# Three later RMS norms of a hybrid diffusion backbone: from a ones-matrix sum per tile to pair sums, token columns and a spread by a scaled identity

## Chip, cores and metric

One core of one Trainium2 chip runs the kernel. The metric is the device time of one execution in microseconds (us), the median of three runs.

## What is computed

The reference is a backbone of two layers over 256 latent tokens and 256 context tokens of width 1024, all float32. Each layer normalises twice, once before its mixer and once before its channel mixer:

```python
def rmsnorm(x, g):
    xf = x.astype(jnp.float32)
    y = xf * lax.rsqrt(jnp.mean(xf * xf, axis=-1, keepdims=True) + EPS)
    return (y * g.astype(jnp.float32)).astype(x.dtype)
...
xn = modulate(rmsnorm(h, norm1_g[layer]), sh1, sc1)      # x * (1 + scale) + shift
h = h + g1 * mixer(xn)                                   # w_in, convolution and attention, w_out
xn2 = modulate(rmsnorm(h, norm2_g[layer]), sh2, sc2)
h = h + g2 * channel_mixer(layer, xn2)                   # layer 0: SwiGLU; layer 1: 2 of 8 experts
```

The shifts, scales and gates come from a matrix product of the conditioning vector with w_ada (six groups of 1024 a layer). In layer 1 only the latent tokens go on after the attention.

## The kernel before

**Layout.** The residual stream h lies with channels on partitions: 8 tiles (KT) of 128 channels, 512 tokens wide (256 from layer 1's output projection on). Weights come in chunks of 2048 columns. SyncE's queue loads a chunk into raw, ScalarE copies it to wh in a rounded float32 type (`split_hi`, L275), VectorE subtracts to get the rest wl (`split_lo`, L281), and TensorE makes three products for each tile, wh·xh, wh·xl and wl·xh (L308 to L310). The activations xh and xl are split likewise. Each of raw, wh and wl has two slots. `gemm_chunk` runs a chunk when all its inputs stand; `gemm_first` runs a stage's first chunk channel tile by channel tile, each as soon as its xl is written.

**The norms.** They have the keys (layer, norm). (0, 0) is at the start and is not changed. The other three are these:

- (0, 1), between layer 0's output projection and its feed-forward. The projection has four chunks (OUT_CH) of two h tiles each. For a chunk VectorE adds the gated product to h (L1899), and ScalarE squares the tiles into tmp (L541, `norm_sq`).
- (1, 0), after the second half of the feed-forward's down projection, whose eight results lie in the eight PSUM banks. VectorE adds them to h (L1952). Behind the norm TensorE sums the modulation rows of layer 1 (`mod_rows`, L457), eight float32 products.
- (1, 1), behind layer 1's output projection and ahead of the router, 256 tokens wide. Here TensorE also turns h round (`residual_pe`, L1026, L1031), ScalarE copies it out (L1038), and both then go on to the router (L996, L1017), whose result decides which tokens each expert's weights meet.

In each of the three, `norm_pe` multiplies a matrix of ones with each tile of squares (L580), so that bank 7 (bank 0 for (1, 0)) holds the sum over channels on all 128 partitions. ScalarE takes the root (L561), VectorE the reciprocal (L586) of 512 or 256 elements, and then VectorE scales h (L601), ScalarE adds the shift and rounds (L573, xh), and VectorE writes the rest (L606, xl).

**Order of the work.** Each engine's instructions are written out by hand in one order, and semaphores join them. On VectorE the loop over the output projection's chunks is `split_lo` of the chunk after, then a wait for the products of this chunk, then h. On TensorE it is the products of chunk j, then `norm_pe` of the two tiles of chunk j - 1. Behind (0, 1) TensorE runs `layer_1_strips` (L437), 32 float32 products for the modulation of layer 1, before `gemm_first` of the feed-forward. ScalarE's order behind a norm is: the last xh, the copy of a modulation row (`mod_row_act`), then `split_hi` of the second chunk.

Of the kernel before, what the change touches and what calls it, by code (L numbers as in the profile page):

```python
# [11 lines left out]
ALU = mybir.AluOpType  # L12
# [3 lines left out]
P = 128  # L16
# [106 lines left out]
def hybrid_backbone(nc, x, c, ctx, c_ctx, w_ada, b_ada, norm1_g, norm2_g, w_in, conv_w, q_norm_g, k_norm_g,  # L123
# [5 lines left out]
    with ExitStack() as stack:  # L129
# [61 lines left out]
        A = o  # L191
        acc, _ = at("acc", A, [P, 4, D])
        z_strips, _ = at("z_strips", Z, [P, 4, 2 * D])
        ada0 = [at("ada0_a", ZONE, [P, 4, 2 * D])[0], at("ada0_b", A, [P, 4, 2 * D])[0]]
        kd, o = at("kd", A, [P, 2, TOK])
        o += 2 * TOK * 4
# [233 lines left out]
            pool.dma_start(layer_1_strip(k), w_ada[1][k * P:(k + 1) * P, g * D:(g + 2) * D]).then_inc(  # L430
                sem("strip_l1"), 16)

        def layer_1_strips(pe):
            pe.wait_ge(sem("strip_l1"), 16 * KT)
            for k in range(KT):
                for b in range(4):
                    last = pe.matmul(ps[32 * b:32 * b + 32, STRIP_BANK, :], cs_wide[:, k, :],  # L437
                                     layer_1_strip(k)[:, b * 512:(b + 1) * 512], start=k == 0, stop=k == KT - 1)
                last.then_inc(sem("strip_mm"), 1)
# [87 lines left out]
        def norm_bank(key):  # L527
            return 0 if key == (1, 0) else NORM_BANK

        def norm_sq(act, key, k0=0, k1=KT):  # L530
            q, w = 2 * key[0] + key[1], norm_w[key]
            for k in range(k0, k1):
                act.wait_ge(*h_ready(key, k))
                if key == (0, 0):
                    if k >= 4:
                        act.wait_ge(sem("sq_used"), max(k - 4, 1))
                    act.activation(sq0[:, k % 4, :], h[:, k, 0:w], ACT.Square).then_inc(sem("sq"), 1)
                    continue
                if k >= 2:
                    act.wait_ge(sem("sq_used"), KT * q + k - 1)  # L540
                act.activation(tmp[:, k % 2, 0:w], h[:, k, 0:w], ACT.Square).then_inc(sem("sq"), 1)  # L541

        def first_sum(dve):
            for k in range(1, KT):
# [12 lines left out]

        def root_act(act, key):
            q, w = 2 * key[0] + key[1], norm_w[key]
            act.wait_ge(sem("sq_used"), KT * (q + 1))  # L560
            act.activation(std[:, 0, 0:w], ps[:, norm_bank(key), 0:w], ACT.Sqrt, bias=eps, scale=1.0 / D).then_inc(  # L561
                sem("std"), 1)

# [9 lines left out]
                act.activation(x2[:, k, :] if key == (1, 1) else xh[:, k, span(s)], tmp4[:, u % 4, :], ACT.Identity,  # L573
                               bias=modc(key[0], s, 3 * key[1] + SH1, k)).then_inc(sem("xh"), 1)

        def norm_pe(pe, key, k0=0, k1=KT):
            q, w = 2 * key[0] + key[1], norm_w[key]
            for k in range(k0, k1):
                pe.wait_ge(sem("sq"), KT * q + k + 1)
                pe.matmul(ps[:, norm_bank(key), 0:w], ones, tmp[:, k % 2, 0:w], start=k == 0,  # L580
                          stop=k == KT - 1).then_inc(sem("sq_used"), 1)

        def root_dve(dve, key):
            q, w = 2 * key[0] + key[1], norm_w[key]
            dve.wait_ge(sem("std"), q + 1)
            dve.reciprocal(rstd[:, 0, 0:w], std[:, 0, 0:w]).then_inc(sem("rstd"), 1)  # L586

        def norm_dve(dve, key):
            q, w = 2 * key[0] + key[1], norm_w[key]
            layer, norm = key  # L590
            if key != (0, 0):
                root_dve(dve, key)
            dve.wait_ge(sem("rstd"), q + 1)
            dve.wait_ge(sem("gain_out"), mods_at[key])
            units = KT * w // SEQ
            for u in range(units + 2):
                if u < units:
                    k, s = norm_unit(key, u)
                    if u >= 4:
                        dve.wait_ge(sem("xh" if key == (1, 1) else "xl"), 2 * KT * q + u - 3)  # L600
                    dve.scalar_tensor_tensor(tmp4[:, u % 4, :], h[:, k, span(s)], gain[:, layer, norm, s, k:k + 1],  # L601
                                             rstd[:, 0, span(s)], ALU.mult, ALU.mult).then_inc(sem("tn"), 1)
# [1046 lines left out]
        def _(pe):  # L1649
# [21 lines left out]
            for layer in range(DEPTH):  # L1671
# [19 lines left out]
                for j in range(OUT_CH):  # L1691
                    if j >= 2:
                        pe.wait_ge(sem(f"h_mixed{layer}"), j - 1)
                    if j == 0:
                        gemm_first(pe, n, w, merged(layer), lambda: block_pe(pe, layer, w // P - 1))
                    else:
                        gemm_chunk(pe, n + j, 0, w)
                    if j >= 1:
                        norm_pe(pe, (layer, 1), 2 * j - 2, 2 * j)
                norm_pe(pe, (layer, 1), KT - 2, KT)  # L1700
                if layer == 0:
                    layer_1_strips(pe)
                    for part, (c0, c1) in enumerate(PARTS):
                        n = first_chunk[0, f"up{part}"]

# [22 lines left out]
                        for j in range(c1 - c0):  # L1728
# [128 lines left out]
        def _(dve):  # L1857
# [19 lines left out]
            for layer in range(DEPTH):  # L1877
# [14 lines left out]
                for j in range(OUT_CH):  # L1892
                    if j < OUT_CH - 1 or layer == 0:
                        split_lo(dve, n + j + 1)
                    dve.wait_ge(sem("gemm_done"), n + j + 1)
                    for mt in range(2):
                        m = 2 * j + mt
# [9 lines left out]
                    if layer and j == OUT_CH - 2:  # L1907
                        m_lo(dve, 0, 0, 0, 0)
                        for k in range(KT):
                            last = dve.tensor_scalar(ada[:, 0, k * P:(k + 1) * P], ident, modc(1, 0, G2, k), None,  # L1910
                                                     ALU.mult)
                        last.then_inc(sem("g2_diag"), 1)
                norm_dve(dve, (layer, 1))
                if layer == 0:
                    for part, (c0, c1) in enumerate(PARTS):
# [30 lines left out]
                        for m in range(KT):  # L1946
# [69 lines left out]
```

## Time and profile before

| | |
|---|---|
| median of three runs | 1275.26 us (1275.17, 1275.26, 1278.08) |
| time of the profiled execution | 1274.71 us |
| its span in the profile | 1272.7 us, granted clock 0.98 |
| TensorE matmul, busy | 1196.6 us (94%) |
| VectorE, busy | 813.4 us (64%) |
| ScalarE, busy | 595.2 us (47%) |

The profile shows one execution. The profiled execution's own time is 2.0 us more than its span. In the profile PE is TensorE's matmuls, PEld its weight loads, DVE VectorE, ACT ScalarE, SP SyncE. A float32 matmul stands as two instructions. PEclk is the clock that TensorE was granted, 1.00 for 2.4 GHz and 0.50 for 1.2 GHz. The three norms lie at about 275 to 309 us, 660 to 688 us and 817 to 839 us of the span.

### The profile page before, as it was taken

The numbers are of one execution on the slowest core, as the hardware profiler recorded it, in microseconds if no ns is written. First come the engines' busy times: TensorE is split into PE (matmuls) and PEld (weight loads), VectorE is DVE, ScalarE is ACT, GpSimd is POOL, SyncE is SP. The second block draws the span as 40 slices with busy tenths as digits, with TensorE's granted clock in tenths as the row PEclk, the third lists the DMA queues.
The fourth block names the chain that finished last, engine by engine and source line by source line (L and its number), as shares of the span: only waits on it lengthen the run. The fifth ranks groups of instructions, "written<-read, shape, count | busy, mean of one in ns | idle before, by whom it ended". The sixth has DMA issues, their size and how long they took to land.

```text
span 1272.7 us, 15450 instructions
## 1 busy us (share of the span) xinstructions
PE 1196.6 (94%) x5968; PEld 965.0 (76%) x5968; DVE 813.4 (64%) x930; ACT 595.2 (47%) x675; POOL 32.0 (3%) x64
## 2 busy tenths in 40 slices
PE   4899999899999999999997988889999999999996
PEld 2576766675888888888874877878888888888884
DVE  2737376727455544232236677568888989889896
ACT  3433248615122211222225447557766776777761
POOL 0000000100110000000000000000000000000000
PEclk8999999899999999999999999889999999999999
DMA  9764610282656462233232340439989989989980
GB/s 371 281 229 144 231 34 1 93 304 67 226 170 209 168 215 90 80 96 99 99 99 66 101 133 2 169 138 350 342 330 337 368 315 339 381 304 347 367 306 36
DMA packets 95686, 255.70 MB, mean 201 GB/s; under 512 B 6350, under 2 KB 55686, under 8 KB 91526
## 3 DMA queue, kind: packets, MB, share of 16 engines
q1 hardware_dynamic: 86224, 212.77, 46.7%
q0 software_dynamic: 8064, 41.95, 8.6%
q8 instruction: 40, 0.66, 0.2%
q10 hardware_dynamic: 1334, 0.13, 0.1%
q14 instruction: 24, 0.20, 0.0%
HBM read 253.77 MB, written 1.05 MB: 200 GB/s over the span
## 4 chain that ended last, share of the span: by engine, by line
PE 85%; DVE 8%; ACT 3%; DMA 1%; issue 1%; ACTq 0%; DVEq 0%
PE ps L308 24%; PE ps L309 24%; PE ps L310 24%; PE ps L766 3%; PE ps L734 2%; PE ps L1211 1%; PE ps L751 1%; DMA router<-in_moe_router_dram 1%; PE ps L580 1%; PE ps L419 1%; DVE tmp L601 1%; DVE wl L281 1%; DVE xl L606 1%; DVE mwl L1195 1%; PE ps L1249 1%
## 5 line engine op out<-in xcount | busy, mean ns | idle before, releaser
L1195 DVE TENSOR_TENSOR mwl<-mraw,mwh 128x2816 fp32r<-128x2816 f32 (+1 forms) x96 | 294.5, 3087 | 33.1 <-ACT mwh L1188 33.0
L308 PE MATMUL ps<-xh,wh 128*128 128x512 f32 (+1 forms) x768 | 287.5, 374 | 18.9 <-DVE xl L606 7.6
L309 PE MATMUL ps<-xl,wh 128*128 128x512 f32 (+1 forms) x768 | 281.7, 367 | 0.0
L310 PE MATMUL ps<-xh,wl 128*128 128x512 f32 (+1 forms) x768 | 281.4, 366 | 0.0
L1188 ACT ACTIVATE mwh<-mraw 128x2816 fp32r<-128x2816 f32 (+1 forms) x96 | 245.9, 2561 | 72.7 <-PE ps L310 71.7
L281 DVE TENSOR_TENSOR wl<-raw,wh 128x2048 fp32r<-128x2048 f32 x59 | 135.1, 2290 | 186.5 <-ACT wh L275 186.3
L308 PEld LDWEIGHTS ps<-xh,wh 128*128 128x128 f32 x768 | 147.4, 192 | 55.9 <-issue 16.1
L275 ACT ACTIVATE wh<-raw 128x2048 fp32r<-128x2048 f32 x59 | 112.6, 1908 | 115.6 <-PE ps L310 91.3
L309 PEld LDWEIGHTS ps<-xl,wh 128*128 128x128 f32 x768 | 147.5, 192 | 22.9 <-issue 0.7
L310 PEld LDWEIGHTS ps<-xh,wl 128*128 128x128 f32 x768 | 147.4, 192 | 23.1
L308 PE MATMUL ps<-mwh,xg_h 128*128 128x512 f32 (+1 forms) x384 | 144.9, 377 | 1.6 <-DVE hg L1438 1.6
L310 PE MATMUL ps<-mwh,xg_l 128*128 128x512 f32 (+1 forms) x384 | 144.0, 375 | 0.0
L309 PE MATMUL ps<-mwl,xg_h 128*128 128x512 f32 (+1 forms) x384 | 143.5, 374 | 0.0
L308 PEld LDWEIGHTS ps<-mwh,xg_h 128*128 128x128 f32 x384 | 72.1, 188 | 13.8 <-issue 1.9
L309 PEld LDWEIGHTS ps<-mwl,xg_h 128*128 128x128 f32 x384 | 72.2, 188 | 11.5
L310 PEld LDWEIGHTS ps<-mwh,xg_l 128*128 128x128 f32 x384 | 72.0, 188 | 10.5
L308 PE MATMUL ps<-mwh,ht_h 128*128 128x512 f32 x176 | 68.9, 391 | 4.0 <-DVE mwl L1195 4.0
L1799 ACT ACTIVATE z<-ps 128x1024 f32<-128x1024 f32 (+1 forms) x18 | 15.0, 833 | 118.2 <-PE ps L310 118.2
L309 PE MATMUL ps<-mwl,ht_h 128*128 128x512 f32 x176 | 68.6, 390 | 0.0
L310 PE MATMUL ps<-mwh,ht_l 128*128 128x512 f32 x176 | 68.6, 390 | 0.0
L308 PE MATMUL ps<-hid_h,wh 128*128 128x512 f32 x176 | 68.5, 389 | 0.0
L309 PE MATMUL ps<-hid_l,wh 128*128 128x512 f32 x176 | 68.5, 389 | 0.0
(233 smaller groups left out, 1421.2 us busy)
## 6 DMA issues: line engine op xcount, KB each, us to landing
mraw<-in_moe_w_dram SPq DMA_DIRECT2D x128, 704.0 KB, 6.5
raw<-in_ffn_w_dram SPq DMA_DIRECT2D x33, 1024.0 KB, 5.3
mraw<-in_moe_w_dram SPq DMA_DIRECT2D x24, 1024.0 KB, 6.3
mraw<-in_moe_w_dram SPq DMA_DIRECT2D x40, 512.0 KB, 7.5
strip_w<-in_w_ada_dram POOLq DMA_DIRECT2D x19, 1024.0 KB, 6.8
raw<-in_w_in_dram SPq DMA_DIRECT2D x18, 1024.0 KB, 5.4
ada<-in_w_ada_dram POOLq DMA_DIRECT2D x32, 512.0 KB, 5.3
raw<-in_w_out_dram SPq DMA_DIRECT2D x8, 1024.0 KB, 6.0
```

What stands on the lines that cost most here:

```text
L275: act.activation(wh[:, s, :], raw[:, s, :], ACT.Copy).then_inc(sem("hi_done"), 1)
L281: dve.tensor_tensor(wl[:, s, :], raw[:, s, :], wh[:, s, :], ALU.subtract).then_inc(sem("lo_done"), 1)
L308: pe.matmul(out_ap, lh, rh, start=first, stop=False)
L309: pe.matmul(out_ap, lh, rl, start=False, stop=False)
L310: return pe.matmul(out_ap, ll, rh, start=False, stop=last)
L419: last = pe.matmul(ps[32 * b:32 * b + 32, STRIP_BANK, :], cs_wide[:, k, :], strip_w[:, t % 3, b * 512:(b + 1) * 512], start=k == 0, stop=k ...
L580: pe.matmul(ps[:, norm_bank(key), 0:w], ones, tmp[:, k % 2, 0:w], start=k == 0, stop=k == KT - 1).then_inc(sem("sq_used"), 1)
L734: last = pe.matmul(ps[:, score_bank(u + r), 0:(k1 - k0) * P], z[rows, 12 + hd // 2, b * P:(b + 1) * P], kd[rows, hd // (HEADS // N_KV), k0 ...
L766: last = pe.matmul(ps[:, 4, (v % 2) * HD:(v % 2 + 1) * HD], pt[:, v % 2, i * P:(i + 1) * P], vtok[:, k0 + i, g * HD:(g + 1) * HD], start=i ...
L1188: act.activation(mwh[:, c % 3, 0:n], mraw[:, m_slot(c), 0:n], ACT.Copy).then_inc(sem("mhi"), 1)
L1195: dve.tensor_tensor(mwl[:, m_slot(c), 0:n], mraw[:, m_slot(c), 0:n], mwh[:, c % 3, 0:n], ALU.subtract).then_inc(sem("mlo"), 1)
L1799: act.activation(z[:, 2 * col:2 * col + 2, 0:w], ps[:, b:b + 2, 0:w], ACT.Copy).then_inc(sem(f"z{layer}"), 1)
```

## The change

For the keys (0, 1), (1, 0) and (1, 1):

- VectorE adds the squares of two neighbouring tiles (`norm_add`). For (1, 0) the eight squares get a buffer of their own, sq8.
- TensorE takes a pair's sum as the stationary operand, one block of 128 tokens at a time, and one column of ones as the moving one (`norm_pe`): the sums over channels land in one column for each block, tokens on partitions.
- Root and reciprocal work on four (two) columns.
- VectorE multiplies an identity with each column, and TensorE multiplies ones with that into bank 7 (`norm_spread`): 1/rms on all partitions, as VectorE's scaling needs it. The scaling reads it from PSUM.
- The spread of (0, 1) stands behind the third of eight strips of `layer_1_strips`; the pair sums and the spread of (1, 0) stand inside `mod_rows`, which itself begins when six of the eight tiles of h are done; the spread of (1, 1) stands ahead of `residual_pe`.

```diff
-        def layer_1_strips(pe):
+        def layer_1_strips(pe, spread):
             pe.wait_ge(sem("strip_l1"), 16 * KT)
             for k in range(KT):
+                if k == 3:
+                    spread()
...
             for v, (s, gi) in enumerate(sums(phase)):
+                if v == 1:
+                    for p in range(KT // 2):
+                        norm_pe(pe, (1, 0), p)
+                if v == 2:
+                    pe.wait_ge(sem("h_ffn"), 2 * KT)
+                    norm_spread(pe, (1, 0))
...
+        def norm_add(dve, key, p):
+            q = 2 * key[0] + key[1]
+            dve.wait_ge(sem("sq"), KT * q + 2 * p + 2)
+            if p >= 2:
+                dve.wait_ge(sem("sq_sum"), KT // 2 * (q - 1) + p - 1)
+            dve.tensor_tensor(pair_sum(key, p), square_of(key, 2 * p), square_of(key, 2 * p + 1), ALU.add).then_inc(
+                sem("sq_used"), 1)
...
-        def norm_pe(pe, key, k0=0, k1=KT):
+        def norm_pe(pe, key, p):
             q, w = 2 * key[0] + key[1], norm_w[key]
-            for k in range(k0, k1):
-                pe.wait_ge(sem("sq"), KT * q + k + 1)
-                pe.matmul(ps[:, norm_bank(key), 0:w], ones, tmp[:, k % 2, 0:w], start=k == 0,
-                          stop=k == KT - 1).then_inc(sem("sq_used"), 1)
+            pe.wait_ge(sem("sq_used"), added(q, p + 1))
+            for b in range(w // P):
+                last = pe.matmul(ps[:, norm_bank(key), b:b + 1], pair_sum(key, p)[:, b * P:(b + 1) * P], ones[:, 0:1],
+                                 start=p == 0 and b == 0, stop=p == KT // 2 - 1 and b == w // P - 1,
+                                 skip_group_check=True)
+            last.then_inc(sem("sq_sum"), 1)
+
+        def norm_spread(pe, key):
+            q, w = 2 * key[0] + key[1], norm_w[key]
+            for b in range(w // P):
+                pe.wait_ge(sem("rstd"), rstd_count(q) + b + 2)
+                last = pe.matmul(ps[:, NORM_BANK, b * P:(b + 1) * P], ones, rstd[:, 0, b * P:(b + 1) * P], start=True,
+                                 stop=True)
+            last.then_inc(sem("spread"), 1)
...
+            nb = w // P
+            dve.reciprocal(std[:, 0, 8:8 + nb], std[:, 0, 0:nb]).then_inc(sem("rstd"), 1)
+            dve.wait_ge(sem("rstd"), rstd_count(q) + 1)
+            for b in range(nb):
+                dve.tensor_scalar(rstd[:, 0, b * P:(b + 1) * P], ident, std[:, 0, 8 + b:9 + b], None, ALU.mult).then_inc(
+                    sem("rstd"), 1)
...
                     if j >= 1:
-                        norm_pe(pe, (layer, 1), 2 * j - 2, 2 * j)
-                norm_pe(pe, (layer, 1), KT - 2, KT)
+                        norm_pe(pe, (layer, 1), j - 1)
+                norm_pe(pe, (layer, 1), OUT_CH - 1)
...
-                    norm_pe(pe, (1, 0))
-                    pe.wait_ge(sem("h_ffn"), 2 * KT)
+                    pe.wait_ge(sem("h_ffn"), 2 * KT - 2)
                     mod_rows(pe, 4)
+            norm_spread(pe, (1, 1))
             residual_pe(pe)
...
                     if j < OUT_CH - 1 or layer == 0:
                         split_lo(dve, n + j + 1)
+                    if j >= 1:
+                        norm_add(dve, (layer, 1), j - 1)
                     dve.wait_ge(sem("gemm_done"), n + j + 1)
...
+                            if part and m >= 2 and m % 2 == 0:
+                                norm_add(dve, (1, 0), m // 2 - 1)
+                    norm_add(dve, (1, 0), KT // 2 - 1)
                     norm_dve(dve, (1, 0))
```

## Rows read from the trace of the kernel before

**Rows 1.** Who waited for whom, 855 to 1272 us: waiter, releaser, total us, times, longest.

```profile
PE ps L308 <- DVE mwl L1195: 4.0, 2, 3.2
```

**Rows 2.** The chain that ended last around norm (0, 1): start us, us, what.

```profile
275.06 1.98 PE ps L580 x4
277.05 0.45 PE ps L308
...
288.19 1.73 PE ps L580 x4
...
296.73 1.28 DVE tmp L601 x3
...
311.24 2.30 DVE wl L281
```

**Rows 3.** The same chain around norm (1, 0).

```profile
675.86 1.27 DVE tmp L601 x3
```

**Rows 4.** The same chain around norm (1, 1).

```profile
830.69 0.89 DVE h L1899 x2
...
832.07 1.13 PE ps L580 x4
833.20 1.75 PE ps L1026 x16
...
840.05 0.38 PE ps L996 x2
```

**Rows 5.** VectorE's and ScalarE's timeline around the output projection's last chunk.

```profile
272.58 1.91 ACT L275 ACTIVATE wh<-raw 128x2048 fp32r<-128x2048 f32 x1 [19.51 <-DMA raw<-in_w_out_dram]
274.59 2.29 DVE L281 TENSOR_TENSOR wl<-raw,wh 128x2048 fp32r<-128x2048 f32 x1 [12.01 <-ACT wh L275]
...
289.92 1.15 ACT L541 ACTIVATE tmp<-h 128x512 f32<-128x512 f32 x2 [10.28 <-PE ps L580]
```

**Rows 6.** TensorE's timeline: float32 products of eight columns, at either clock.

```profile
840.60 0.61 PE L1000 MATMUL ps<-const,lg_part 128*128 128x8 f32 x4 [0.18 <-DVE lg_part L1067]
844.78 0.60 PE L1007 MATMUL ps<-route,const 128*128 128x8 f32 x2 [3.57 <-DVE route L1088]
845.23 0.57 PE L1008 MATMUL ps<-route,const 128*128 128x8 f32 x2
```

**Rows 7.** Two of VectorE's operations, by line (duration ns least, median, most) and in the timeline.

```profile
L548 DVE TENSOR_TENSOR sq_sum<-sq_sum,sq x6: 691/692/692, 25.8 to 29.7; 128x512 f32<-128x512 f32 x6
827.88 1.65 DVE L1910 TENSOR_SCALAR ada<-const,mod 128x128 f32<-128x128 f32 x8
```

**Rows 8.** Timeline: root and reciprocal of one column, 240 to 242 us.

```profile
240.80 0.29 ACT L903 ACTIVATE osq<-osq,const 128x1 f32<-128x1 f32 x1
241.13 0.16 DVE L957 RECIPROCAL osq<-osq 128x1 f32<-128x1 f32 x1 [1.44 <-ACT osq L903]
```

**Rows 9.** Timeline: work that covers or gates the norms; the first products behind a wait.

```profile
292.52 3.64 PE L437 MATMUL ps<-z_strips,cs_wide 128*32 128x512 f32 x32
...
299.52 0.50 PE L308 MATMUL ps<-xh,wh 128*128 128x512 f32 x1
...
313.59 0.50 PE L308 MATMUL ps<-xh,wh 128*128 128x512 f32 x1 [1.81 <-DVE wl L281]
...
659.46 6.36 DVE L1952 SCALAR_TENSOR_TENSOR h<-ps,mod,h 128x256 f32<-128x256 f32 x16 [1.75 <-PE ps L310]
...
671.55 7.03 PE L457 MATMUL ps<-acc,const 128*8 128x512 f32 x16
...
692.70 0.39 PE L308 MATMUL ps<-xh,wh 128*128 128x256 f32 x1 [3.06 <-DVE wl L281]
```

**Rows 10.** Busy time by stretch: length, PE, PEld, DVE, ACT, POOL, granted clock, DMA share, GB/s.

```profile
273.50:277.00 3.50, 1.96 (x5) 0.68 (x4) 2.41 (x2) 3.50 (x4) 0.00 (x0) 1.00 0.04 12
314.00:317.40 3.40, 3.40 (x10) 2.65 (x9) 2.88 (x3) 1.28 (x1) 1.06 (x2) 0.52 0.76 221
692.70:696.40 3.70, 3.70 (x18) 3.70 (x19) 2.22 (x1) 0.00 (x0) 0.00 (x0) 0.54 0.71 215
```

More of the change, by code:

```diff
@@ L193, in hybrid_backbone @@
         z_strips, _ = at("z_strips", Z, [P, 4, 2 * D])
+        sq8, _ = at("sq8", ZONE, [P, KT, TOK])
         ada0 = [at("ada0_a", ZONE, [P, 4, 2 * D])[0], at("ada0_b", A, [P, 4, 2 * D])[0]]
@@ L528, in norm_bank, with added, rstd_count, rstd_of @@
             return 0 if key == (1, 0) else NORM_BANK
+        def added(q, p):
+            return KT + KT // 2 * (q - 1) + p
+        def rstd_count(q):
+            return (0, 1, 2 + NBLK, 3 + 2 * NBLK)[q]
+        def rstd_of(key, s):
+            return rstd[:, 0, span(s)] if key == (0, 0) else ps[:, NORM_BANK, span(s)]
+        def square_of(key, k):
+            return sq8[:, k, 0:norm_w[key]] if key == (1, 0) else tmp[:, k % 2, 0:norm_w[key]]
+        def pair_sum(key, p):
+            if key == (1, 0):
+                return sq8[:, 2 * p, :]
+            return (std, rstd)[p % 2][:, 1, 0:norm_w[key]]
+        def norm_add(dve, key, p):
[5 more added lines that the diff above has]
+                sem("sq_used"), 1)
         def norm_sq(act, key, k0=0, k1=KT):
@@ L538, in norm_sq @@
                     continue
-                if k >= 2:
-                    act.wait_ge(sem("sq_used"), KT * q + k - 1)
-                act.activation(tmp[:, k % 2, 0:w], h[:, k, 0:w], ACT.Square).then_inc(sem("sq"), 1)
+                if k >= 2 and key != (1, 0):
+                    act.wait_ge(sem("sq_used"), added(q, k // 2))
+                act.activation(square_of(key, k), h[:, k, 0:w], ACT.Square).then_inc(sem("sq"), 1)
         def first_sum(dve):
@@ L559, in root_act @@
             q, w = 2 * key[0] + key[1], norm_w[key]
-            act.wait_ge(sem("sq_used"), KT * (q + 1))
+            if key == (0, 0):
+                act.wait_ge(sem("sq_used"), KT)
+            else:
+                act.wait_ge(sem("sq_sum"), KT // 2 * q)
+                w = w // P
             act.activation(std[:, 0, 0:w], ps[:, norm_bank(key), 0:w], ACT.Sqrt, bias=eps, scale=1.0 / D).then_inc(
@@ L585, in root_dve @@
             dve.wait_ge(sem("std"), q + 1)
-            dve.reciprocal(rstd[:, 0, 0:w], std[:, 0, 0:w]).then_inc(sem("rstd"), 1)
+            if key == (0, 0):
+                dve.reciprocal(rstd[:, 0, :], std[:, 0, :]).then_inc(sem("rstd"), 1)
+                return
+            nb = w // P
[4 more added lines that the diff above has]
+                    sem("rstd"), 1)
         def norm_dve(dve, key):
@@ L592, in norm_dve @@
                 root_dve(dve, key)
-            dve.wait_ge(sem("rstd"), q + 1)
+            if key == (0, 0):
+                dve.wait_ge(sem("rstd"), 1)
+            else:
+                dve.wait_ge(sem("spread"), q)
             dve.wait_ge(sem("gain_out"), mods_at[key])
@@ L601, in norm_dve @@
                     dve.scalar_tensor_tensor(tmp4[:, u % 4, :], h[:, k, span(s)], gain[:, layer, norm, s, k:k + 1],
-                                             rstd[:, 0, span(s)], ALU.mult, ALU.mult).then_inc(sem("tn"), 1)
+                                             rstd_of(key, s), ALU.mult, ALU.mult).then_inc(sem("tn"), 1)
                 if u >= 2 and key != (1, 1):
@@ L1698, in _ @@
                     if j >= 1:
-                        norm_pe(pe, (layer, 1), 2 * j - 2, 2 * j)
-                norm_pe(pe, (layer, 1), KT - 2, KT)
+                        norm_pe(pe, (layer, 1), j - 1)
+                norm_pe(pe, (layer, 1), OUT_CH - 1)
                 if layer == 0:
-                    layer_1_strips(pe)
+                    layer_1_strips(pe, lambda: norm_spread(pe, (0, 1)))
                     for part, (c0, c1) in enumerate(PARTS):
@@ L1912, in _ @@
                         last.then_inc(sem("g2_diag"), 1)
+                norm_add(dve, (layer, 1), OUT_CH - 1)
                 norm_dve(dve, (layer, 1))
```

## The prediction, made before the changed kernel was run

> **What bounds the kernel now.** I read the page's busy times first. TensorE is busy for 94% of the span, so a gain can lie only where TensorE waits, or in TensorE's own work. The waits behind the routing come next: in the last 417 us TensorE waits 4.0 us for weights [rows 1]. What a norm gives or costs ahead of that therefore moves everything behind it, almost one to one. Then the chain that ended last was read at the three norms. In each it leaves TensorE and runs over squares, root and reciprocal to VectorE's scaling [rows 2 to 4]. The reader is to see two kinds of place there. At (0, 1) and (1, 0) the chain stays on VectorE up to the first wait for the second chunk's weights, so the start of the scaling is what counts. At (1, 1) it goes back to TensorE at once: turning h round and the router's transposes run without a pause from 833.2 to 840.4 us [rows 4], so there TensorE's start counts and VectorE's doesn't. The timelines of each engine, last, say what stands behind what in each order.
>
> **Prices.** The one-column product isn't in the trace. Nearest is the eight-column one with the same 128 by 128 float32 stationary operand: four instructions in 0.61 us, the last of them 0.26, so one every 0.12 us. At the low clock one stands every 0.215 (0.43 for two) [rows 6]. I take 0.12, and keep 0.215 as the upper bound. Below, no price of a stationary block goes under the strips' 0.11 (64 instructions in 7.0 us) [rows 9]. The 512-column product that is replaced takes two instructions of 0.43. So a pair of tiles costs TensorE 8 x 0.12 = 0.95 us in place of 1.73 [rows 2], and for 256 tokens 0.47 in place of 0.86. A spread is 8 instructions of 128 columns, 0.95, and for two blocks 0.47. An addition of two tiles is 0.69 [rows 7], about 0.61 where others follow at once, and for 256 tokens 0.4. Root on four columns is 0.29 and reciprocal 0.2 with its hand-over, by the one-column ones [rows 8]; before, the reciprocal alone was 3.36 [rows 2]. Four scaled identities take 0.87, two 0.47 (eight in 1.65) [rows 7]. Reading 1/rms from PSUM is taken as free: additions to h that read PSUM follow each other in 0.39 us (16 in 6.36), and so do the scalings that read SBUF (1.27 for three) [rows 3, 9].
>
> The Trainium skill's page TensorE: Matmul & The Clock Gate, section Back-to-back issue gap, lists about 60 cycles, 25 ns, between matmuls of up to 64 moving columns in isolation. By it 32 one-column instructions would take 0.8 us and not 3.8, and the sum at (1, 0) would be some 2 us better. The eight-column row, at 0.12, goes against it for a stream in which each instruction has its own stationary operand.
>
> **Norm (0, 1).** The last weight chunk of the output projection lands late: ScalarE waits 19.5 us for it, and VectorE's `split_lo` runs from 274.59 to 276.88 [rows 5]. Before, TensorE did the second pair's sums meanwhile, at 275.06, and began the last chunk at 277.05 [rows 2]. Now the pair's addition is queued on VectorE behind that `split_lo`, TensorE's sums wait for the addition, and the last chunk is queued on TensorE behind the sums. The addition ends at 277.5, the sums at 278.5, so the chunk begins 1.4 us later. What the first pair's cheaper sums give, 0.8, is lost in the same wait. Next: the last squares end at 291.07 + 1.4 = 292.5 [rows 5], the addition at 293.2, the sums at 294.15. Root, reciprocal and scaled identities would be done 1.5 us after, at 295.7. But the spread stands behind three eighths of the strips, 2.6 us [rows 9], so it begins at 296.8 and ends at 297.8. The scaling starts at 297.9, against 296.73 [rows 2]: 1.15 us later. TensorE begins the feed-forward at 294.15 + 7.0 + 0.95 = 302.1 in place of 299.52, and at the pace of the last chunk (11.1 us for 48 products) [rows 2] is done at 313.2. Weights for its second chunk are ready at 313.5 + 1.15 = 314.7 [rows 2], so they still set it. Sum: **+1.15**.
>
> **The clock there.** TensorE now waits from 272.7 (the chunk before begins 0.8 earlier) to 277.5, 4.8 us in place of 1.5. The clock fell behind waits of 1.81 and 3.06 us, to 0.52 and 0.54 of full over the next 3.4 to 3.7 us, and not behind the present wait here [rows 9, 10]. Eight 512-wide instructions at 0.43 in place of 0.23 cost about 1.6 us; 18 instructions of 256 columns in 3.6 us in place of 2.15 cost 1.5. I count **+1.6**, with bounds 0 and 3.2 (a stretch twice as long). The same page, section What's actually happening, says that the slow state is the default and that activity releases it; the trace agrees with the 0.52 behind a wait of 1.81 us, and by the rule the fall is the likelier case here.
>
> **Norm (1, 0).** Squares no longer wait for tmp. Three additions go between VectorE's updates of h, which take 0.78 a tile [rows 9]. Six tiles are done at 665.5, and `mod_rows` begins: its first two products 1.7 us, to 667.2; three pairs' sums 24 x 0.12 = 2.8, to 670.0. The last tile is updated at 667.7, squared at 668.3, added at 669.0, so TensorE doesn't wait for it: the fourth pair is done at 671.0. Root, reciprocal and identities end at 672.6, under the next two modulation products (to 672.7). The spread ends at 673.7, and scaling starts at 673.8 against 675.86 [rows 3]: **-2.05**. The other four modulation products end at 677.1, after the first xl stands (673.8 + 2.6), but TensorE needs 0.9 us a tile and VectorE 1.6, so VectorE sets the end as before. With 0.215 an instruction it is 3.8 us more, at worst +1.3 in all.
>
> **Norm (1, 1).** Two pairs of sums ahead of the last chunk save 0.4 each, so it ends 0.8 us earlier and h is updated at 830.8. Squares end at 831.5, the addition at 831.95, the sums at 832.6. TensorE then waits for root (832.9), reciprocal (833.1) and two identities, and spreads until 833.85. Before, it went straight on at 833.04 to 833.20 [rows 4]; the long reciprocal lay beside ScalarE's copies of h and TensorE's transposes and cost nothing. With those now behind the spread, so are the copies, ScalarE's shifts behind them, and the router. Sum: **+0.8**; with 0.215 an instruction +1.3.
>
> **The sum.** 1.15 + 1.6 - 2.05 + 0.8 = +1.5 us. The profiled execution took 1274.71, so 1276.2 against its own time. The median is 0.55 above it, so the median forecast is **1276.8 us**. That is within 0.3% of before (3.8 us), about what a measurement of this kernel can tell from no change.
>
> **Rivals.**
>
> *A, the likeliest:* as above, one fall of the clock at (0, 1). 0.45; its own range 1275 to 1279.
>
> *B, no fall at (0, 1):* the short sums may count as work enough, or the wait may be shorter if the weights land earlier. Then -0.1: 1275.2. For it speaks that 1.5 us of waiting brought none; against it that 3.06 us did. 0.17.
>
> *C, the other side, slower:* at (1, 1) TensorE waits 1.7 us for the last addition and about 1 us more for the identities, with 1 us of short work between. If the clock falls there and stays down, the work from 833.85 on, 7.2 us without a pause, runs at up to twice its time. It decides once 4.6 us of that are at half clock (+2.3 over A). At full length it is +7.2: 1279 to 1284. Behind 841 us, where short products alternate with waits, the low clock stayed for the router's ten products [rows 6]. Against it: transposes of 128 columns follow closely from 833.85. 0.18.
>
> *D, a product with one moving column takes 0.215 us at full clock:* (0, 1) +0.8 to +1.5, (1, 0) +3.8, (1, 1) +0.5, so +5 to +6 over A: 1282. Against it: nothing in the rows makes one column dearer than eight. 0.06.
>
> *E, faster:* the falls that the trace of before has at 313.59, at 692.70 and behind 844.78 cost 1.6, 1.5 and, over the router's ten instructions alone, 1.0 us. Shifted work may escape some of them. With the first two gone the sum is -1.6, and beyond -3.8 it needs the fall at (0, 1) to be absent too. 0.14: 1270 to 1275.
>
> **Chances and range.** Slower by over 0.3%: most of C, all of D, a little of A, 0.21. Faster: the better half of E, a little of B, 0.1. Same: 0.69. The range leaves out the far ends of C, D and E: 1272.5 to 1281.
>
> **What would show it.** In the profile after: the late `split_lo` ends, then a norm addition, then eight short matmuls before the last output chunk, which starts at about 278.5; PEclk near 0.5 in the 3 to 4 us behind; the spread of (0, 1) between strips, after a VectorE wait of over 1 us; scaling at (1, 0) two microseconds earlier; the transposes of `residual_pe` 0.8 us later. The forecast is wrong if one-column matmuls stand more than 0.15 us apart, or if the granted clock differs at (1, 1) and through the router.

## The result, and the profile after

The changed kernel takes **1288.21 us** in the median (1286.99 to 1290.6, 6 runs) beside 1275.33 (6 runs) for the kernel before on the same chip: ratio 1.0088, 95% interval 1.0073 to 1.0104, so 9 to 13 us slower. The forecast was 1276.8, with a range of 1272.5 to 1281. The ratios in this document aren't quotients of the medians; they differ from those by up to 0.0013. The profiled span is 1286.7 us, with granted clock 0.968, in place of 1272.7 and 0.98.

The busy times say little. TensorE's busy time is up by 7 us, its share the same, VectorE's hardly changed (the 8 us saved on reciprocals went into additions and scaled identities):

```profile
PE 1203.4 (94%) x6020; PEld 976.3 (76%) x6020; DVE 814.2 (63%) x952; ACT 593.9 (46%) x675; POOL 32.1 (2%) x64
```

**Where the two traces part.** The large products (wh·xh and the experts') are the same 1504 instructions in both. I subtracted the start of each one before from its start after. Between the norms the difference is flat, so it splits by stage. The same table serves for every experiment; the names of its rows are explained with them, further down. Columns are places in the kernel before's own time; entries are us later than there. The starts are on the recorder's own clock, on which the kernel before begins 0.3 to 0.4 us later than the others. Counted from the start of each span, as in the timelines, the entries of a row would all be 0.3 to 0.4 higher; differences between its columns stay the same. A "low stretch" below is one in which TensorE's granted clock is 0.50.

| kernel | 236, ahead of the norms | 326, behind (0, 1) | 663, ahead of (1, 0) | 693, behind (1, 0) | 811 | 870, behind (1, 1) and router | 1262, end |
|---|---|---|---|---|---|---|---|
| changed kernel | 2.48 | 7.07 | 7.06 | 9.60 | 9.74 | 11.65 | 13.27 |
| only01 | 0.08 | 4.62 | 4.62 | 4.61 | 4.06 | 4.08 | 4.12 |
| only10 | 2.23 | 2.31 | 2.31 | 3.45 | 2.81 | 2.85 | 2.83 |
| only11 | 2.18 | 2.21 | 2.21 | 2.22 | 4.72 | 7.03 | 8.61 |
| own_buf | 0.12 | 4.65 | 4.65 | 4.37 | 3.91 | 5.79 | 7.35 |
| filled | 2.61 | 4.45 | 4.44 | 7.57 | 6.87 | 7.56 | 9.17 |
| ordered | 0.52 | 2.65 | 2.65 | 2.40 | 1.73 | 2.61 | 4.22 |
| before_fill | 2.19 | 0.45 | 0.45 | 0.45 | -1.43 | -2.91 | -1.29 |
| split10 | -0.09 | -0.07 | -0.07 | -1.79 | -3.68 | -3.68 | -1.11 |
| own10 | 1.72 | 1.95 | 1.95 | 1.42 | 1.57 | 1.54 | 4.14 |
| split10_fill | 2.20 | 0.87 | 0.87 | 3.99 | 2.51 | 1.00 | 2.59 |
| more_fill | -0.50 | -2.34 | -2.34 | -0.57 | -4.19 | -5.64 | -4.01 |
| all_fixed | 1.37 | -0.15 | -0.15 | 1.37 | -1.76 | -3.84 | -2.26 |
| old_norms_fill | 1.42 | -0.48 | -0.48 | -0.48 | -2.91 | -4.27 | -2.66 |
| run_fill | 2.36 | 1.15 | 1.15 | 1.18 | -0.88 | -2.12 | -0.54 |

In the changed kernel that is +4.6 at (0, 1), +2.5 at (1, 0), +1.9 at (1, 1), and 2.5 + 1.6 us at places that no norm touches. The first column varies from -0.5 to 2.6 between kernels that are alike up to there, with the number and length of low stretches around 20, 40 and 173 us. So the total of a single profile is uncertain by some 3 us, and the differences between columns are the better evidence.

**Norm (0, 1).** TensorE's timeline, with its idle time and releaser in brackets:

```profile
280.73 1.87 PE L618 MATMUL ps<-const,rstd 128*128 128x1 f32 x8 [4.82 <-DVE rstd L561]
...
295.50 0.95 PE L618 MATMUL ps<-const,std 128*128 128x1 f32 x8
299.32 1.05 PE L618 MATMUL ps<-const,rstd 128*128 128x1 f32 x8 [2.88 <-DVE rstd L561]
300.31 4.48 PE L440 MATMUL ps<-z_strips,cs_wide 128*32 128x512 f32 x24
304.72 1.16 PE L627 MATMUL ps<-rstd,const 128*128 128x128 f32 x8
```

VectorE's first scalings, behind the spread:

```profile
305.91 1.27 DVE L660 SCALAR_TENSOR_TENSOR tmp<-h,gain,ps 128x256 f32<-128x256 f32 x3 [4.11 <-PE ps L627]
```

TensorE's stretches, as in [rows 10]:

```profile
280.70:286.70 6.00, 5.97 (x18) 5.10 (x19) 4.35 (x6) 1.15 (x2) 0.00 (x0) 0.50 0.63 197
286.70:295.00 8.30, 8.30 (x37) 6.83 (x37) 0.00 (x0) 0.00 (x0) 0.00 (x0) 0.99 0.32 110
300.30:304.70 4.40, 4.40 (x25) 1.02 (x24) 1.05 (x5) 0.26 (x1) 0.00 (x0) 0.61 0.01 4
```

The forecast wait of 4.8 us is there to the tenth, in front of the second pair's sums. The reader is to see what follows it: six microseconds at half clock, in which the eight one-column instructions take 1.87 us and not 0.95, and the other 4.1 us hold ten large ones (18 instructions in all) where 18 large ones would pass at 0.23 each. Then there is a second wait, 2.88 us, and a second low stretch over the strips: 24 instructions in 4.48 us, where [rows 9] have 32 in 3.64. The scaling, behind the spread, starts 9.2 us later by the timelines than before (305.91 against 296.73).

**Norm (1, 0).** VectorE's timeline, then the stretch over TensorE's modulation rows:

```profile
672.09 1.66 DVE L2014 SCALAR_TENSOR_TENSOR h<-ps,mod,h 128x256 f32<-128x256 f32 x4
675.99 0.69 DVE L561 TENSOR_TENSOR sq<-sq 128x512 f32<-128x512 f32 x1 [2.25 <-PE ps L618]
676.60 0.87 DVE L2014 SCALAR_TENSOR_TENSOR h<-ps,mod,h 128x256 f32<-128x256 f32 x2
678.17 0.69 DVE L561 TENSOR_TENSOR sq<-sq 128x512 f32<-128x512 f32 x1 [0.70 <-ACT sq L575]
```

```profile
679.30:686.00 6.70, 6.70 (x19) 3.26 (x20) 1.11 (x6) 0.40 (x2) 0.00 (x0) 0.51 0.01 2
```

The third addition waits 2.25 us for TensorE's sums of the first pair, and the last tile of h is queued behind it on VectorE. TensorE had put the first modulation products ahead of those sums. Behind that the clock is low for 6.7 us, over products that the spread stands behind.

**Norm (1, 1).** The chain that ended last, and TensorE's timeline:

```profile
842.19 0.62 PE ps L618 x4
...
842.83 0.27 ACT std L599
...
843.12 0.18 DVE std L638
...
843.33 0.30 DVE rstd L641
...
843.67 1.22 PE ps L627 x4
```

```profile
844.68 2.87 PE L1085 MATMUL ps<-const,h 128*128 128x128 f32 x16
847.38 1.95 PE L1090 MATMUL ps<-ada,const 128*128 128x128 f32 x16
```

Root, reciprocal and identities are as short as priced, 0.27, 0.18 and 0.30 a step. But h's transposes take 2.87 us where [rows 4] have 1.75: the clock was low from 843.2 on.

### The profile page after: what moved, and what is told of

Same layout as the page of the kernel before. It is cut to its first block, busy times and chain, and to the rows that moved or that the text cites. A ratio compares the mean times of both kernels' runs of the same rounds, so it can differ in the third digit from the quotient of the medians.

```text
span 1286.7 us, 15577 instructions
## 1 busy us (share of the span) xinstructions
PE 1203.4 (94%) x6020; PEld 976.3 (76%) x6020; DVE 814.2 (63%) x952; ACT 593.9 (46%) x675; POOL 32.1 (2%) x64
## 4 chain that ended last, share of the span: by engine, by line
PE 83%; DVE 9%; ACT 3%; DMA 3%; issue 1%; ACTq 0%; DVEq 0%
PE ps L309 23%; PE ps L310 23%; PE ps L311 23%; PE ps L825 2%; DMA raw<-in_w_out_dram 2%; PE ps L793 2%; DVE wl L282 1%; DMA router<-in_moe_router_dram 1%; PE ps L810 1%; PE ps L1270 1%; PE ps L420 1%; DVE tmp L660 1%; DVE xl L665 1%; DVE mwl L1254 1%; PE ps L1308 1%
```

## The experiments

All times are medians. Each stands beside the kernel before's in the same series: 1276.83 (21 runs) for only01, only10, only11 and own_buf; 1277.15 (31) for filled, ordered, before_fill and split10; 1276.22 (31) for own10, split10_fill, more_fill and all_fixed; 1277.32 (18) for old_norms_fill and run_fill.

**One norm at a time.** `NEW` holds the keys 2·layer + norm in the new form; the others keep the code of before.

```diff
+        NEW = (1,)        # only01; (2,) in only10, (3,) in only11
```

> Only norm (0, 1) is in the new form, the other two as before. Theory 1 (each norm pays where the two traces part, (0, 1) 8.2 us of it, most of that because TensorE's longer waits bring the low clock over the last output chunk and the first strips): 8 us over the kernel before, 1283. Theory 2 (the loss is made by the three together, for instance because they shift each other's place against the clock's falls, and 2.5 us of it lie ahead of all three norms): 2 to 4 us over, 1278 to 1279.

> Only norm (1, 0) is in the new form. Theory 1: 2 us over the kernel before, 1277.4, with a low clock over the modulation rows and VectorE waiting about 2 us for TensorE's first pair sum ahead of its third addition. Theory 2 (that wait and the low clock came only from the shifts ahead of it): the 2 us gain of the prediction, 1273.

> Only norm (1, 1) is in the new form. Theory 1: 2.3 us over the kernel before, 1277.6: 0.8 us from the order and the rest from a low clock over the first transposes of h. Theory 2 (order alone): 0.8 us over, 1276.1.

Measured: only01 1281.22 us, ratio 1.0037 (1.0025 to 1.0050). only10 1278.35, 1.0015 (1.0006 to 1.0025). only11 1280.39, 1.0019 (1.0007 to 1.0031). By these each norm alone is slower: 4.7, 1.9 and 2.4 us (4.4, 1.5 and 3.6 by the medians), and the sum is 9.0 of the change's 11.2. By stage, from the table, they cost +4.5, +1.1 and +2.3 at their own place. (only11's profile is its slowest run, 1283.58, and has another +2.5 between 693 and 811 us, where nothing was changed.) So theory 1 stands in kind: each norm pays where the traces part. It had (0, 1) at 8, though. Two of those 8 us were the variation ahead of the norms, and 1.6 more are given back, since the low stretch of before at 313.59 [rows 9, 10] doesn't come. only01's stretches:

```profile
277.80:284.20 6.40, 6.01 (x18) 5.14 (x19) 4.70 (x7) 1.34 (x3) 0.00 (x0) 0.50 0.66 189
298.30:301.70 3.40, 3.40 (x24) 0.85 (x16) 0.94 (x5) 0.00 (x0) 0.00 (x0) 0.55 0.00 0
```

**own_buf.** All three new, without the wait that (1, 0) doesn't need:

```diff
-            if p >= 2:
+            if p >= 2 and key != (1, 0):
                 dve.wait_ge(sem("sq_sum"), summed(q, p - 1))
```

> All three norms new, but at (1, 0), where the squares and sums have their own buffer, VectorE's third and fourth additions no longer wait for TensorE's pair sums. Theory 1 (VectorE's 2.25 us wait there is what takes away the gain forecast for (1, 0)): the scaling of (1, 0) starts about 2 us earlier than in the changed kernel and the time is 2 us less, 1286. Theory 2 (the low clock over the modulation rows sets the scaling, as the spread stands behind two of those products): less than 0.7 us less, 1287.5 to 1288.2.

Measured: 1283.77 us, ratio 1.0060 (1.0039 to 1.0081); 1288.21 was 1.0088. At (1, 0) the table has -0.28 in place of +2.54. Theory 1's direction holds. The gain is 2.8 us, and the low stretch is shorter too (3.4 us and not 6.8), so the 2.8 are not all the wait's. The low stretch isn't gone, and it comes though VectorE no longer waits and TensorE waited only 1.35 us ahead of it. TensorE's timeline of own_buf, and its stretches:

```profile
670.57 1.88 PE L466 MATMUL ps<-acc,const 128*8 128x512 f32 x4 [1.35 <-DVE h L2039]
672.38 3.73 PE L639 MATMUL ps<-const,sq 128*128 128x1 f32 x32
676.04 2.81 PE L466 MATMUL ps<-acc,const 128*8 128x512 f32 x4
678.78 1.86 PE L650 MATMUL ps<-rstd,const 128*128 128x128 f32 x8
```

```profile
672.40:676.00 3.60, 3.60 (x33) 3.60 (x32) 0.98 (x2) 1.91 (x2) 0.00 (x0) 1.00 0.00 0
676.90:680.30 3.40, 3.40 (x10) 1.66 (x9) 0.64 (x4) 0.00 (x0) 0.00 (x0) 0.50 0.03 5
```

Busy all the time, TensorE still loses its clock right behind the 32 one-column products.

**filled.** Idle products, read by nobody, in the new waits, and at (1, 0) the sums in two runs:

```diff
+        def fill(pe, count, bank=4, a=0):
+            for _ in range(count):
+                pe.matmul(ps[:, bank, a:512], ones, const[:, 0:512 - a], start=True, stop=True)
...
+                    if layer == 0 and j == 2:
+                        fill(pe, 5)
                     if j >= 1:
                         norm_pe(pe, (layer, 1), j - 1)
+                fill(pe, 3 if layer == 0 else 2)
                 norm_pe(pe, (layer, 1), OUT_CH - 1)
...
+            fill(pe, 1)
             norm_spread(pe, (1, 1))
...
+                    if v == 0:          # in mod_rows, behind each half's product
+                        norm_pe(pe, (1, 0), 2 * half)
+                        norm_pe(pe, (1, 0), 2 * half + 1)
```

> own_buf with idle products (ones times a constant table, 512 columns, into a free bank, read by nobody) where TensorE newly waits: 5 ahead of the second pair's sums and 3 ahead of the last at (0, 1), 2 ahead of the last pair and 1 ahead of the spread at (1, 1); and at (1, 0) the sums of pairs 0, 1 and of 2, 3 stand behind one modulation product each, so that no run of one-column products is longer than 2 us. Theory 1 (most of the loss is the low clock behind waits and behind runs of one-column products): the low clock over the last output chunk, the first strips, the modulation rows and the transposes goes, and norms (0, 1), (1, 0), (1, 1) cost about +2, -2 and +1 in place of +4.5, -0.3, +1.9; 1279 to 1280. Theory 2 (the order is the loss, and more work on TensorE only adds to it): as own_buf or slower, 1284 or more.

Measured: 1276.74 us, ratio 1.0002 (0.9986 to 1.0017). With the same arithmetic, 11 products more and the sums of (1, 0) split, the loss of own_buf (1.0060) is gone, and the split can't have done it, as the stage (1, 0) got worse (below). The profile is of the slowest of its ten runs (1284.75), and even there (0, 1) costs 1.8 us and not 4.5, and (1, 1) 0.7 and not 1.9. The last chunk still has a low stretch, but it comes later and is 3.4 us long, with none of the one-column products in it, and none stands over the strips. Theory 2, the order alone, is out: it had more work only adding time. At (1, 0) theory 1 missed: +3.1, with a low stretch of 10 us. TensorE's timeline of filled at (0, 1), its stretch at full clock and the one that is left at half:

```profile
275.64 4.45 PE L606 MATMUL ps<-const 128*128 128x512 f32 x10
281.02 1.05 PE L643 MATMUL ps<-const,rstd 128*128 128x1 f32 x8 [0.93 <-DVE rstd L574]
```

```profile
276.00:281.00 5.00, 4.09 (x10) 1.52 (x8) 2.93 (x3) 4.75 (x4) 0.00 (x0) 1.00 0.13 41
...
283.10:286.50 3.40, 3.40 (x10) 2.66 (x9) 2.23 (x2) 0.62 (x2) 0.00 (x0) 0.50 0.73 238
```

**ordered.** own_buf with squares and additions of (0, 1) ahead of the splits, the spread behind two strips, and the spread of (1, 1) behind h's transposes:

```diff
                 for j in range(OUT_CH):
+                    if layer == 0 and j >= 1:
+                        norm_sq(act, (layer, 1), 2 * j - 2, 2 * j)      # VectorE: norm_add
                     if j < OUT_CH - 1 or layer == 0:
                         split_hi(act, n + j + 1)                        # VectorE: split_lo
...
-                if k == 3:
+                if k == 2:
                     spread()
...
-            norm_spread(pe, (1, 1))
             residual_pe(pe)            # the spread now inside it, behind the transposes
```

> own_buf with another order: at (0, 1) ScalarE squares and VectorE adds ahead of their splits of the next chunk of weights, and the spread stands behind two strips; at (1, 1) the spread stands behind the transposes of h. Theory 1 (the clock): TensorE still waits for the late weights at (0, 1), 3 to 4 us, so a low clock over the last output chunk stays; (0, 1) costs about +2.5 to +3, (1, 1) about 0. Theory 2 (order): (0, 1) costs 0 or less, (1, 1) 0, and the time is that of the kernel before or 1 to 2 us less.

Measured: 1279.52 us, ratio 1.0019 (1.0003 to 1.0034). (0, 1) costs 2.1, (1, 1) 0.9. So this order gives back about 2.4 us of own_buf's 4.5 at (0, 1). It isn't order alone that differs: the low stretch over the chunk is 3.4 us long where own_buf has 6.8, and the one over the strips 6.8 where own_buf has 3.4. With this order the norm still doesn't break even. TensorE now waits for the late weights alone, and the clock falls all the same, over the chunk and again over the strips. TensorE's timeline and stretches of ordered:

```profile
273.70 0.95 PE L639 MATMUL ps<-const,rstd 128*128 128x1 f32 x8
278.19 0.77 PE L309 MATMUL ps<-xh,wh 128*128 128x512 f32 x1 [3.54 <-DVE wl L282]
```

```profile
278.00:281.40 3.40, 3.21 (x8) 2.59 (x9) 2.18 (x6) 1.75 (x3) 0.00 (x0) 0.50 0.56 161
295.00:301.80 6.80, 6.80 (x33) 3.38 (x37) 1.34 (x6) 0.26 (x1) 0.00 (x0) 0.50 0.01 2
```

**before_fill.** No norm changed; `fill` as above, in waits that the kernel before has:

```diff
                         gemm_first(pe, n, w, normed(layer, 0))
+                        fill(pe, 3 * layer)
...
                                 gemm_first(pe, n1, TOK, normed(0, 1))
+                                fill(pe, 2)
...
+            fill(pe, 4, 7, 128)
             pe.wait_ge(sem("selected"), 1)
...
             pe.wait_ge(sem("g2b"), 1)
+            fill(pe, 1, 5)
```

> The kernel before, only with idle products in waits that it has: 2 behind the feed-forward's first chunk, 3 behind layer 1's first chunk, 4 in the router ahead of its ranks and 1 ahead of the gather. Theory 1 (a fall of the clock is brought by too little work of TensorE, and idle products keep it off): the low stretches at 314, 693 and 843 us go and the time falls by 1.6 + 1.5 + 3, to 1269 to 1270. Theory 2 (the falls come at their own times, whatever TensorE does): no change or slower by what the products stick out of the waits, 1276 to 1277.

Measured: 1274.46 us, ratio 0.9977 (0.9962 to 0.9992): 2.9 us faster (by the ratio) by doing more. Theory 1 holds at its first two places: -1.7 at (0, 1)'s end, and -1.5 just behind 693 us. In the router it gives 1.5, half of what was expected, as 3.4 of the 10 us of low clock stay. The whole gain is less than the sum of the three, and less than theory 1's 6 us, because low stretches stand at 1245 and 1255 us in this profile that the kernel before doesn't have; they cost 1.6 (the table's last column). The stretches that [rows 10] have at 0.52 and 0.54, in before_fill:

```profile
314.00:317.40 3.40, 3.31 (x11) 1.73 (x10) 3.27 (x3) 3.39 (x3) 0.50 (x1) 1.00 0.05 11
...
694.00:697.40 3.40, 3.40 (x31) 3.40 (x30) 1.73 (x1) 0.00 (x0) 0.00 (x0) 1.00 0.82 240
```

**split10 and own10.** Norm (1, 0) alone in the new form, without the needless wait; in split10 the sums are in two runs as in filled, in own10 in one.

```diff
+        NEW = (2,)
...
+            if p >= 2 and key != (1, 0):
```

> Only norm (1, 0) in the new form, without the wait of the additions for TensorE, and with the sums split into two runs with a modulation product between. Theory 1 (the wait and the low clock behind a long run of one-column products took the forecast gain): no low clock over the modulation rows, scaling about 2 us earlier than in the kernel before; 1273.5. Theory 2 (the one-column products bring the low clock in runs of any length here): scaling at about the time of before, 1275 to 1276.

> Only norm (1, 0) new, its additions not waiting for TensorE, its 32 one-column products in one run. Theory 1 (the additions' wait was the loss in only10, and the low clock at (1, 0) comes and goes with where the work falls, not with the length of the run): 1274 to 1275, as split10. Theory 2 (the long run of one-column products brings the low clock each time): 1.5 us over split10, 1276, and low over the modulation rows.

Measured: split10 1274.13 us, ratio 0.9980 (0.9965 to 0.9996); own10 1276.35, 0.9994 (0.9985 to 1.0003). split10's profile is the one where no low clock came at (1, 0), and the next one, at 692.70, stayed away too. It shows the forecast for that norm: scaling starts 1.5 us earlier than in [rows 3], and the stage gives 1.7. The chain of split10:

```profile
666.76 1.88 PE ps L639 x16
668.64 0.95 PE ps L463 x2
669.59 1.88 PE ps L639 x16
671.47 1.81 PE ps L463 x4
673.28 1.10 PE ps L650 x8
...
674.41 1.26 DVE tmp L685 x3
```

own10's profile has the low stretch there (3.4 us) and gives 0.5. The difference of 2 us between them is what theory 2 of own10 had, but the intervals overlap, and the next experiments say that the split isn't what helped.

**split10_fill, more_fill, run_fill.** split10 with before_fill's products; more_fill adds five; run_fill is that with the sums in one run.

```diff
+                    pe.wait_ge(sem("h_ffn"), KT + 2)        # more_fill, run_fill
+                    fill(pe, 2, 1)
                     pe.wait_ge(sem("h_ffn"), 2 * KT - 2)
...
+                        fill(pe, 3 * layer, 0)              # more_fill, run_fill
                         gemm_first(pe, n, w, merged(layer), ...)
```

> split10 and the idle products of before_fill together. Theory 1 (the gain at (1, 0) and the clock's are separate): 2.5 + 2.7 us, 1271 to 1272. Theory 2 (both gains are the same dodged fall behind layer 1's first chunk): 1273.5 to 1274.5.

> split10_fill with 2 idle products more in TensorE's wait at (1, 0), ahead of the first modulation row, and 3 in its wait of 3 us ahead of layer 1's output projection. Theory 1: the low clock over that projection ends earlier and the one at (1, 0) doesn't come: 1 to 2 us less than split10_fill, 1270. Theory 2 (the work there is too thin all around the waits): no less, or 0.4 us more.

> more_fill with the 32 one-column products of norm (1, 0) in one run again. Theory 1 (the split made the low stretch longer, 6.8 to 10.2 us in four profiles of five against 3.4 in the unsplit ones): a low stretch of 3.4 us, 1 to 2 us less than more_fill, 1270 to 1271. Theory 2 (the grouping doesn't matter): as more_fill, 1272.

Measured: split10_fill 1277.35 us, ratio 1.0000 (0.9990 to 1.0010), so neither theory: its stage (1, 0) costs 3.1, with 10.2 us at low clock. more_fill 1271.91, 0.9967 (0.9955 to 0.9978). run_fill 1273.85, 0.9966 (0.9956 to 0.9977), the same within the intervals. The idle products ahead of layer 1's output projection do what was expected: from 693 to 811 us more_fill gains 3.6, 1.5 of it at layer 1's first chunks. At (1, 0) the split sums have the longer low stretch, as run_fill's theory 1 had it (though the changed kernel, unsplit, has 6.8 us too); the stage costs +1.8 in more_fill and 0.0 in run_fill, but the whole times don't tell them apart. In both profiles the idle products fill TensorE's wait at (1, 0), and its row has no gap of over 0.15 us ahead of the fall, back to 293 us. The fall comes all the same, while the one-column products run. So no wait is needed for it. TensorE's timeline of run_fill:

```profile
665.50 1.88 PE L606 MATMUL ps<-const 128*128 128x512 f32 x4
667.30 1.88 PE L466 MATMUL ps<-acc,const 128*8 128x512 f32 x4
669.12 3.99 PE L643 MATMUL ps<-const,sq 128*128 128x1 f32 x32
673.04 3.27 PE L466 MATMUL ps<-acc,const 128*8 128x512 f32 x4
```

The stretches over the sums and modulation rows, more_fill and then run_fill:

```profile
668.90:675.70 6.80, 6.80 (x20) 3.42 (x21) 1.05 (x5) 0.26 (x1) 0.00 (x0) 0.50 0.00 0
```

```profile
672.40:675.80 3.40, 3.40 (x9) 1.00 (x8) 1.05 (x5) 0.26 (x1) 0.00 (x0) 0.51 0.00 0
```

**all_fixed.** All three norms new with every remedy: own_buf's, ordered's, the split sums, 8 idle products at (0, 1) and (1, 1), and before_fill's.

```diff
                     if j >= 1:
                         norm_pe(pe, (layer, 1), j - 1)
+                    if layer == 0 and j == 2:
+                        fill(pe, 3)
+                fill(pe, 3 if layer == 0 else 2)
                 norm_pe(pe, (layer, 1), OUT_CH - 1)
```

> All three norms new, with the order of ordered, the split sums of split10, idle products at (0, 1), (1, 1) and those of before_fill. Theory 1 (low clock and order together are the whole loss, and the new form itself is worth 2 us at (1, 0) and up to 1.5 at (0, 1)): 1270 to 1272, as split10_fill. Theory 2 (at (0, 1) and (1, 1) the new form costs by its longer row of short steps): 2 to 3 us over split10_fill, 1274 to 1275.

Measured: 1276.24 us, ratio 1.0003 (0.9992 to 1.0013). Neither theory had this time: both put it at 1275 or less. Its best run is at 1273.2, and that one is profiled; its worst is at 1280.3. By stage the new form is worth nothing at (0, 1) (-1.5, where before_fill has -1.7 with the old one) and 0.6 at (1, 1) (-2.1 against -1.5). What is left of the norms is (1, 0), +1.5. The whole time says the same more strongly: before_fill, with the old norms and without 8 of the idle products, has 0.9977.

**old_norms_fill.** more_fill with norm (1, 0) in its old form: the kernel before with 13 idle products, and no norm changed.

> more_fill with norm (1, 0) in its old form too (so the kernel before with 12 idle products and one more, 13 in all, in five waits, and nothing else). Theory 1 (the new form's one-column products bring a low clock at (1, 0) that costs more than the form gives): no low clock there, and 1 to 2 us less than more_fill, 1270 to 1271. Theory 2 (the low stretches at (1, 0) are chance, and the form gives 2 us): 1 to 2 us more than more_fill, 1273 to 1274.

Measured: **1272.02 us, ratio 0.9961 (0.9947 to 0.9974)**, the fastest with more_fill, 5 us under the kernel before. No low clock at (1, 0) in its profile, and nothing lost there (0.00). So with the other waits filled the new form of (1, 0) gives nothing that can be measured: 0.9967 and 0.9961, each against the kernel before in its own series, have overlapping intervals. Both theories' times were off by 1 us, in opposite directions.

## Why the prediction was wrong

**What held.** The prices: one-column instructions stand 0.12 us apart at full clock (32 in 3.73 us, own_buf), additions 0.69, scaled identities 0.88 for four, root and reciprocal 0.27 and 0.18, and the scaling from PSUM keeps its 0.39 us pace. The 25 ns on the Trainium skill's page TensorE: Matmul & The Clock Gate, section Back-to-back issue gap, isn't reached in such a stream; the rows decided rightly. At half clock they stand 0.23 apart (eight in 1.87), and the forecast had 0.215. The queue argument held too: the 4.8 us wait at (0, 1), and the scaling there held back by the spread's place in the strips.

**The term of the clock at (0, 1) was sized 1.6 and is about 3.3.** It was sized as one fall. There are two: one over the chunk, 6 us long, and a second behind the last pair's addition over the strips. Together that is some 4.7 us: 0.9 for the sums themselves at half clock, 2.0 for the large products behind them, 1.8 for the strips. From it go 1.6 for the low stretch of before that no longer comes (rival E had named it). That makes 3.1; the stage's 4.6 less the forecast 1.15 for the order makes 3.4. The forecast had priced the wait ahead of the last sums (2.88 us) as time only. filled shows that most of this is the clock: with idle products in both waits (0, 1) costs 1.8 and not 4.5. What the order alone costs is not shown; 1.15 is the forecast's own figure, and in filled and ordered the clock still differs from before.

**Norm (1, 0) failed at "squares no longer wait for tmp ... so TensorE doesn't wait for it".** The working took the separate buffer to remove every wait. The diff keeps one: the third addition waits until TensorE has summed the first pair, which stands behind two modulation products. The diff in the section on the change shows that line, and the sum has no term for it: it was put at nothing without a reason. It holds VectorE, and the last tile of h behind it, for 2.25 us; own_buf, without it and with a low stretch of half the length, gives 2.8 back. The second miss is the clock. A low stretch stood at (1, 0) in ten of the eleven profiles with the new form there, and in none of the five with the old one (the kernel before included). In all ten the fall comes while the one-column products run or within 1.3 us of their end. The forecast counted falls only behind waits; the changed kernel and only10 do have one of 1.12 us inside the sums, the other eight have none there, and in more_fill and run_fill there is none ahead of them either. Why one-column products should bring the fall is not shown, nor why split10 was spared. In split10 the stage gave 1.7 us of the forecast 2.05.

**Norm (1, 1), sized 0.8, is 1.9 to 2.3.** Rival C named the place and the cause, a low clock over h's transposes, but wanted 4.6 us of low clock to matter at all; what came was about 3.4, worth 1.1 us on the transposes (2.87 in place of 1.75).

**The sum.** 1.5 forecast. By the table the three stages cost 4.6, 2.5 and 1.9 where the forecast had 2.75, -2.05 and 0.8, so the largest miss is (1, 0) with 4.6 us, then (0, 1) with 1.8 and (1, 1) with 1.1. Measured by single norms 4.7 + 1.9 + 2.4 = 9.0, and 11.2 for all. The other 2.2 us have no norm to go to in the table; the low stretches at 20 to 240 and near 1260 us vary between kernels that are alike there, and one near 1260 stands in 13 of the 15 changed or experimental profiles, two of them with all norms in the old form, but not in that of before. I can't say whether the change brings it more often; that is left open, as are the times at which the clock falls. The range was too narrow for its own argument: three places with low clock were each named or nameable, and were taken as separate mishaps when the change makes all three alike, by more short steps and waits on TensorE. The last is argued and not shown place by place. Idle products alone took the kernel before from 1277.3 to 1272.0. The trace agrees here with the Trainium skill's page TensorE: Matmul & The Clock Gate, section What's actually happening, by which activity on TensorE releases the slow state, so far as waits are concerned; it should have been followed through at all three places. At (1, 0) TensorE's busy row alone doesn't tell: in run_fill the clock fell to 0.51 with no gap in it.

## What to carry to other kernels

A change that turns wide products into narrow ones plus a relay of short steps saves columns but thins TensorE's work; count the clock at every place where it does, also where TensorE looks busy, and count every semaphore that the diff keeps when a buffer is added. If a wait can't be removed, a few products that nobody reads are worth trying in it first: here they gave 5 us in the kernel before, and the new norms nothing on top. When the times of one kernel vary by a few microseconds, compare the starts of the same instructions stage by stage before explaining a total.

## What the hardware showed that I had not expected

- One instruction of a float32 product with one moving column takes 0.12 us at full clock (32 in 3.73 us), the same as with eight columns [rows 6], and at half clock 0.23 (eight in 1.87 us). Each product is two such instructions.
- The granted clock fell from 1.00 to 0.50 right behind 3.6 us in which TensorE's row shows no gap at all, only one-column products (own_buf), and in run_fill while they ran, with no gap of over 0.15 us in the row since 293 us.
- Ten idle products in four waits made a kernel 0.23% faster, thirteen in five 0.39%.
- The kernel before took from 1274.6 to 1282.8 us over its 31 runs in one series, while its first three had looked like 1275.2 and one 1278.1.
